# Delta heads with one plain eviction per solved value, keys scaled ahead of the scan, one direction's Y written by ScalarE, and the fourth weight slot used from merge unit three

## The chip, the cores and the metric

The kernel runs on 1 core of one Trainium2 chip. The time is the device time of one execution in microseconds; before the change it is 2467.07 us, the median of 3 runs (2466.01 to 2470.07). The engines are TensorE (PE, with its weight loads PEld), VectorE (DVE), ScalarE (ACT), GpSimd (POOL) and SyncE (SP, which only issues DMAs here). Each works through its own instructions in order, and they meet through semaphores.

## The reference

Two layers of a hybrid encoder over 512 tokens of width 1024. Cut to what matters:

```python
proj = x @ W_in                        # q/k/v/z/beta/decay of 8 delta heads, q/k/v of attention, two gates
q, k = l2norm(silu(conv(q))) * 128**-.5, l2norm(silu(conv(k)));  v = silu(conv(v))
# per head, once forward and once backward over the tokens, in chunks (the reference: 64, the kernel: 128)
g      = cumsum(g) ;  decay[i,j] = exp(g_i - g_j) for i >= j
lmat   = strict(beta_i * (k_i . k_j) * decay) + I
t_inv  = inverse(lmat)
u, w   = t_inv @ (beta * v), t_inv @ (beta * exp(g) * k)
for each chunk:
    v_new = u - w @ S
    o     = (exp(g) * q) @ S + ((q @ k.T) * decay) @ v_new
    S     = exp(g_last) * S + (exp(g_last - g) * k).T @ v_new
o = rms_norm(o_fwd + o_bwd) * norm_w * silu(z)
attn = banded_attention(rope(q_sw), rope(k_sw), v_sw, sinks)
merged = sigmoid(gate_A) * (o @ W_A) + sigmoid(gate_B) * (attn @ W_B)
x = layer_norm(alpha * x + merged @ W_out)
x = layer_norm(alpha * x + swiglu(x))
```

All of it is fp32. The kernel works out the chunked form with chunks of 128 tokens, so 4 chunks.

## The kernel before

**Stages.** Per layer: projection and convolution of the delta heads' q, k and v (to about 191 us in layer 0), the eight delta heads one after the other (191 to 574 us, and 1408 to 1794 in layer 1), the 16 attention blocks (to about 748), the merge of both branches (8 weight units), the output projection with its norm, gate-up, down, norm. An fp32 product of weights is made of three products of high and low parts: `xh,wh`, `xh,wl` and `xl,wh` (lines 565 to 567).

**Weights.** They come from one stream in units of 512 KB, 150 per layer, in a fixed order. SyncE loads unit after unit into one of three slots; a fourth, spare slot (`w_raw_spare`, with `wh_spare` and `wl_spare`) shares its memory with the probabilities of attention (`pr`, `pT`), so it can't be used from the delta heads to the end of attention. `slot_table()` says at build time which slot each unit gets: the one used longest ago, of four where `wide` holds, else of three. GpSimd splits a loaded unit into `wh` (line 526) and `wl` (line 529). Ahead of the first load into the spare slot SyncE waits for the last product of attention, and only then goes on in the stream.

**A delta head.** `head` exists once for each engine (PE line 796, ACT 1234, DVE 1652). It works on both directions, r = 0 forward and r = 1 backward, with 4 chunks side by side in 512 columns of a PSUM bank. The inverse of the triangular matrix is made in six levels, each doubling the size of the inverted blocks, in fp16, with Y the inverse so far, X its transpose and NA the negated matrix (high part NAh, rest NAl). In a level TensorE multiplies Y with NAh for r = 0 and 1 (line 808), VectorE masks that into V (1685), TensorE makes V X for Y (819) and X V for X (823), and the new Y is evicted by VectorE (1697, block-wise 1694 in levels with small blocks) and the new X by ScalarE (1245, 1242). In level 1 VectorE makes NAl between V and Y (1689). After the six levels Y is corrected once in higher precision (`E`, `y_fix`; VectorE adds it up in YF, line 1712).

Then come the four steps of the scan; in step n the forward direction is at chunk n and the backward one at chunk 3 - n. A step: products of the state with the keys (PE 869), R from them by VectorE (1718), the solved value as YF R (878), which ScalarE evicts twice, as VN with the scale beta (1273), for the products within the chunk (862, with the query matrix QKT), and as VS with the scale `bdl` = beta times decay to the chunk's edge (1276), for the state (890, against the keys `kn`); VectorE updates the state S (1738); the state's product with the queries (896) is evicted by ScalarE as O1 (1284), and VectorE adds both parts of the output (1670, 1677).

**Order around it.** Into the gaps of the heads TensorE puts steps of other products (`fill`, line 708: the projections of z, the gates and attention's q, k, v; one step is eight to a tile). The tables FILL, ORDER, SPOTS and `share()` say which steps stand at which spot ("L1" to "L6" behind the levels, "E", "S0" to "S3" in the scan). ScalarE evicts a finished tile in `fill_out` (line 1089), after levels 2, 4 and 6, behind E and in the steps, and for each tile of attention's q or k it issues four DMAs that turn halves around (1126); VectorE adds the rotary terms (1640) in its own `fill_out`. In layer 0 and 1 alike, the q and k tiles come to ScalarE in head 0 (behind the steps), after level 2 in heads 1, 2, 4, 5 and 7, after level 4 in heads 3 and 6, and after level 6 in head 5.

The same gaps hold the front work of the next head. In the steps ScalarE makes its decays: `egl` (1197) and DT = exp of the decay differences (1199, four pieces a direction), both directions in step 1 (`front_decays`). VectorE makes TMP = DT beta (1563) and NAT = TMP times the key-key product, NAh is its high part by ScalarE, and QKT = DT times the query-key product (1576). TensorE makes the key-key products in step 2 ahead of the state's (760, bank 4) and the query-key products at the end of step 2 (760, bank 5); the latter wait until both directions' DT stand, as the bank held the decays' differences. `front_start` (VectorE) makes the first Y and X and `bdl` for the next head. In the last head of a layer there is no next head, and ScalarE instead normalises the finished outputs: `head_out` (1132) and `z_out` (1139), in pieces between its evictions. Attention starts behind it with its softmax, ahead of which ScalarE does `head_out(7)` and evicts the tile v0.

## Time and profile before

| | before |
|---|---|
| runs, median (lowest to highest) | 2467.07 us (2466.01 to 2470.07) |
| profiled execution, its own time | 2462.6 us |
| span of the profiled execution | 2460.8 us |
| PE busy | 2308.6 us (94%), 13528 matmuls |
| PEld busy | 1848.4 us (75%) |
| DVE busy | 1142.8 us (46%), 2026 instructions |
| ACT busy | 836.4 us (34%), 2250 instructions |
| POOL busy | 1135.5 us (46%), 674 instructions |
| chain that ended last | PE 78%, DVE 14%, ACT 4%, issue 2% |
| read from HBM | 169.94 MB |

The profile is that of one execution. Busy is the time in which an engine works on an instruction; a matmul's weight load overlaps the matmuls before it. The chain that ended last is the work followed back from the last instruction to what released each step: 78% of it are TensorE's own instructions, and VectorE's 14% are places where TensorE waited for VectorE or was released by it. The granted clock is the share of TensorE's full 2.4 GHz that it had in a stretch; 0.5 is 1.2 GHz. In the timeline of the sections below, the idle time of an engine ahead of an instruction stands in square brackets with what ended it; PS is PSUM, and xN says how many instructions one line stands for.

### The profile page before, as it was taken

The page shows a single profiled execution, that of the slowest core. Times are in us where ns is not written, and L with a number is a line of the kernel's source. Part 1 is how long each engine was busy: PE and PEld are TensorE (multiplying, and loading weights), DVE is VectorE, ACT ScalarE, POOL GpSimd, SP SyncE. Part 2 cuts the span into 40 slices and gives each one's busy share as a digit, 9 for nine tenths or more (in the row PEclk, how much of TensorE's full clock was granted, in tenths as well). Part 3 has the DMA queues.
Part 4 walks back from the last instruction along what each step waited for, and adds up shares of the span by engine and source line. Part 5 has one row for each costly group of instructions (what it writes and reads, how often), then busy time and mean ns, then how long its engine had stood idle before and what let it go on. Part 6 is the DMA issues. An engine that isn't in the chain of part 4 may idle for free.

```text
span 2460.8 us, 34274 instructions
## 1 busy us (share of the span) xinstructions
PE 2308.6 (94%) x13528; PEld 1848.4 (75%) x13528; DVE 1142.8 (46%) x2026; ACT 836.4 (34%) x2250; POOL 1135.5 (46%) x674
## 2 busy tenths in 40 slices
PE   8998999998998999999999899998999988999997
PEld 6876777777776788888777777776777777888886
DVE  4567767764443331110255776677544447211103
ACT  3544444455651211110045444444566502111100
POOL 5442323333435556666544432233333265666664
PEclk9999999999999999999999999999999999999999
DMA  4221111111113233232322211111112142323322
GB/s 145 69 77 39 44 52 39 44 52 38 58 44 137 94 94 95 94 94 95 96 97 75 69 42 41 49 45 46 48 35 61 35 149 90 103 95 99 115 94 77
DMA packets 53886, 182.64 MB, mean 74 GB/s; under 512 B 7520, under 2 KB 8160, under 8 KB 53728
## 3 DMA queue, kind: packets, MB, share of 16 engines
q1 hardware_dynamic: 44496, 160.71, 20.5%
q10 hardware_dynamic: 9232, 19.74, 2.6%
q8 instruction: 108, 1.77, 0.3%
q14 instruction: 50, 0.41, 0.1%
HBM read 169.94 MB, written 4.19 MB: 71 GB/s over the span
## 4 chain that ended last, share of the span: by engine, by line
PE 78%; DVE 14%; ACT 4%; issue 2%; DMA 1%; POOL 1%; ACTq 0%; DVEq 0%; SPq 0%; POOLq 0%
PE PS L565 21%; PE PS L567 21%; PE PS L566 21%; DVE Y L1697 3%; PE PS L930 2%; PE PS L997 2%; PE PS L944 1%; ACT DT L1199 1%; PE PS L890 1%; DVE conv_acc L1601 1%; PE PS L808 1%; DVE V L1685 1%; PE PS L819 1%; PE PS L878 1%; DVE Y L1694 1%
## 5 line engine op out<-in xcount | busy, mean ns | idle before, releaser
L526 POOL TENSOR_SCALAR wh<-w_raw 128x1024 fp32r<-128x1024 f32 (+1 forms) x253 | 270.2, 1068 | 1039.0 <-DMA w_raw<-stream 1038.6
L529 POOL TENSOR_TENSOR wl<-w_raw,wh 128x1024 fp32r<-128x1024 f32 (+1 forms) x253 | 607.3, 2400 | 21.1
L565 PE MATMUL PS<-xh,wh 128*128 128x512 f32 x1440 | 600.4, 417 | 16.3 <-DVE conv_acc L1601 4.3
L567 PE MATMUL PS<-xl,wh 128*128 128x512 f32 x1440 | 570.9, 396 | 0.0
L566 PE MATMUL PS<-xh,wl 128*128 128x512 f32 x1440 | 569.0, 395 | 0.0
L565 PEld LDWEIGHTS PS<-xh,wh 128*128 128x128 f32 x1440 | 275.8, 192 | 72.1 <-issue 6.2
L567 PEld LDWEIGHTS PS<-xl,wh 128*128 128x128 f32 x1440 | 274.5, 191 | 61.1
L566 PEld LDWEIGHTS PS<-xh,wl 128*128 128x128 f32 x1440 | 276.3, 192 | 46.8
L1601 DVE SCALAR_TENSOR_TENSOR conv_acc<-PS,cw,conv_acc 128x510 f32<-128x510 f32 x192 | 143.9, 749 | 133.8 <-ACT conv_acc L1168 128.6
L1941 DVE TENSOR_TENSOR hf<-sg,PS 128x512 f32<-128x512 f32 x44 | 30.3, 688 | 354.5 <-PE PS L567 354.5
L1832 DVE SCALAR_TENSOR_TENSOR x<-x,PS 128x1024 f32<-128x1024 f32 x12 | 14.6, 1220 | 268.4 <-PE PS L567 268.4
L526 POOL TENSOR_SCALAR wh_spare<-w_raw_spare 128x1024 fp32r<-128x1024 f32 x48 | 53.7, 1119 | 179.2 <-DMA w_raw_spare<-stream 179.1
L1685 DVE TENSOR_TENSOR V<-PS,lev_mask 128x512 f16<-128x512 f32 x192 | 123.1, 682 | 12.5 <-PE PS L808 9.1
L529 POOL TENSOR_TENSOR wl_spare<-w_raw_spare,wh_spare 128x1024 fp32r<-128x1024 f32 x48 | 116.0, 2417 | 4.0
L1245 ACT CAST X<-PS 128x512 f16<-128x512 f32 x128 | 70.8, 586 | 127.0 <-PE PS L823 116.9
L1412 ACT ACTIVATE hh<-hf 128x512 fp32r<-128x512 f32 x44 | 27.9, 633 | 247.6 <-DVE hf L1941 247.6
L566 PE MATMUL PS<-wh,hl 128*128 128x512 f32 x256 | 100.9, 394 | 0.0
L565 PE MATMUL PS<-wh,hh 128*128 128x512 f32 x256 | 100.9, 394 | 0.0
L567 PE MATMUL PS<-wl,hh 128*128 128x512 f32 x256 | 100.9, 394 | 0.0
L1397 ACT ACTIVATE ln_rs<-ln_rs 128x1 f32<-128x1 f32 x16 | 3.2, 203 | 282.4 <-DVE ln_rs L1855 282.4
L565 PE MATMUL PS<-xh,wh_spare 128*128 128x512 f32 x224 | 90.9, 406 | 5.2 <-issue 4.1
L1697 DVE CAST Y<-PS 128x512 f16<-128x512 f32 x128 | 82.3, 684 | 27.8 <-PE PS L819 27.8
(276 smaller groups left out, 4390.8 us busy)
## 6 DMA issues: line engine op xcount, KB each, us to landing
w_raw<-stream SPq DMA_DIRECT2D x252, 512.0 KB, 3.4
w_raw_spare<-stream SPq DMA_DIRECT2D x48, 512.0 KB, 3.5
x<-x_in ACTq DMA_DIRECT2D x6, 512.0 KB, 8.5
qx<-qx ACTq DMA_DIRECT2D x48, 64.0 KB, 2.0
raw<-raw ACTq DMA_DIRECT2D x32, 64.0 KB, 2.0
ln_g<-ln_rows ACTq DMA_DIRECT2D x4, 512.0 KB, 4.4
ln_b<-ln_rows ACTq DMA_DIRECT2D x4, 512.0 KB, 5.7
x_park<-x ACTq DMA_DIRECT2D x4, 512.0 KB, 4.1
```

The lines of the kernel that those rows point to most:

```text
L526: nc.gpsimd.tensor_scalar(wh[s][:, w], w_raw[s][:, w], 1.0, 1.0, ALU.mult, ALU.mult).then_inc(w_hi_done, 1)
L529: nc.gpsimd.tensor_tensor(wl[s][:, w], w_raw[s][:, w], wh[s][:, w].bitcast(F32), ALU.subtract).then_inc(split_done, 1)
L565: mm(o, ah, bh, start=first, stop=False)
L566: mm(o, al, bh, start=False, stop=False)
L567: return mm(o, ah, bl, start=False, stop=last)
L930: mm(PS[:, half * 2 + t, j * P:(j + 1) * P], qx[part, g * 2 + t, b * P:(b + 1) * P], kz[part, g, (lo + j) * P:(lo + j + 1) * P], start=j = ...
L997: ins = mm(to, v_tok[:, lo + j, g * HD:(g + 1) * HD], of_half, start=j == 0, stop=j == hi - lo - 1)
L1245: copy(X[r][:].rearrange("p c t -> p (c t)"), PS[:, 3 * r + 2, :]).then_inc(x_upd[r], 1)
L1601: STT(conv_acc[s][:, lo:hi], PS[:, s, lo + d:hi + d], w, conv_acc[s][:, lo:hi], ALU.mult, ALU.add).then_inc(conv_step, 1)
L1685: TT(V[r][:], bank(3 * r), rows(y_mask[r][lev]), ALU.mult).then_inc(v_ready[r], 1)
L1697: nc.vector.tensor_copy(Y[r][:], bank(3 * r + 1)).then_inc(y_upd[r], 1)
L1941: TT(hf[j][:], sg[j][:], PS[:, 2 * j + 1, :], ALU.mult).then_inc(ff_h, 1)
```

## The change

- **Slots.** The spare slot may be used from the fourth unit of the merge (`WIDE_FROM`), not from the first. So the first unit of the merge that lies in it is unit 3, and SyncE's wait for the end of attention stands ahead of that load.
- **Values.** ScalarE evicts the solved value once, without a scale (TR), for both uses. Beta goes into the query matrix: QKT is made of TMP (DT beta) in place of DT. As TMP has a minus sign, the output of the first step is negated in its eviction, and later outputs are O1 minus the product. The scale `bdl` goes into the keys: VectorE multiplies the keys of three chunks for each direction (`scaled_keys`), forward into a new buffer `kb`, backward in place in `kn`, behind its `fill_out` of level 6. `bdl` itself is made in level 4 (`edge_scales`), no longer in `front_start`. TensorE waits for the scaled keys at step 0.
- **Y of one direction.** ScalarE writes Y of direction 1 in each level, between its X of direction 0 and X of direction 1; VectorE writes only that of direction 0. NAl is made in `front_start`, no longer in level 1.
- **Decays.** `front_decays` makes direction 0 in step 1 and direction 1 in step 2, behind the evictions of O1. The eviction of filling tiles in step 1 is left out in all but the last head; step 2 takes them.
- **v0.** The filling tile v0 is evicted ahead of the last head's normalisation, not behind it.

```diff
+WIDE_FROM = AT_MERGE * 2 + 3
...
-        wide = u % UNITS >= AT_MERGE * 2 or u % UNITS < WIDE_END
+        wide = u % UNITS >= WIDE_FROM or u % UNITS < WIDE_END
...
@@ PE: head @@
-                            pe.wait_ge(vn_ready[r], n * 4 + step + 1)
+                            pe.wait_ge(tr_out[r], n * 4 + step + 1)
...
-                            mm(PS[:, 2 + r, P:2 * P], QKT[s][r][:, c, :], VN[r][:], start=True,
+                            mm(PS[:, 2 + r, P:2 * P], QKT[s][r][:, c, :], TR[r][:], start=True,
...
-                                pe.wait_ge(vs_ready[r], n * 3 + step + 1)
-                                mm(PS[:, r, P:2 * P], kn[s][:, chunk[r], :], VS[r][:], start=True,
+                                pe.wait_ge(tr_out[r], n * 4 + step + 1)
+                                if step == 0:
+                                    pe.wait_ge(kb_ready[r], n + 1)
+                                keys = kb[:, chunk[0], :] if r == 0 else kn[s][:, chunk[1], :]
+                                mm(PS[:, r, P:2 * P], keys, TR[r][:], start=True,
...
@@ ACT: front_decays, head @@
-                def front_decays(m, t):
-
-                    for r in range(2):
+                def front_decays(m, t, directions=(0, 1)):
+
+                    for r in directions:
...
                     for lev in range(1, 7):
                         for r in range(2):
+                            if r == 1:
+                                act.wait_ge(xv_mm[1], n * 6 + lev)
+                                if lev in BLOCK_LEVELS:
+                                    new = PS[:, 4, :].rearrange("p (c t) -> p c t", c=CHUNKS)
+                                    for a, b in new_blocks(lev, False):
+                                        ins = copy(Y[1][a, :, b], new[a, :, b])
+                                    ins.then_inc(y_upd[1], 1)
+                                else:
+                                    copy(flat(Y[1][:]), PS[:, 4, :]).then_inc(y_upd[1], 1)
                             act.wait_ge(vx_mm[r], n * 6 + lev)
...
-                            if step == 0:
-                                act.wait_ge(bdl_done, n * 2 + r + 1)
-                            A(VN[r][:], PS[:, r, 2 * P:3 * P], ACT.Copy,
-                              scale=ht[s][:, T_BETA, r, c:c + 1]).then_inc(vn_ready[r], 1)
-                            if step < CHUNKS - 1:
-                                A(VS[r][:], PS[:, r, 2 * P:3 * P], ACT.Copy,
-                                  scale=bdl[s][r][:, c:c + 1]).then_inc(vs_ready[r], 1)
+                            copy(TR[r][:], PS[:, r, 2 * P:3 * P]).then_inc(tr_out[r], 1)
...
                             if more:
-                                front_decays(n + 1, 1 - s)
-                            fill_out(ISSUED[h, "S0"])
+                                front_decays(n + 1, 1 - s, (0,))
+                            else:
+                                fill_out(ISSUED[h, "S0"])
...
                         if step == 2:
+                            if more:
+                                front_decays(n + 1, 1 - s, (1,))
                             fill_out(ISSUED[h, "S1"])
...
+                fill_out(ORDER.index(("v", 0, FILL.index(("v", 0)))) + 1)
                 act.wait_ge(rno_dve, l * 4 + 4)
                 head_out(HEADS - 1)
-                fill_out(ORDER.index(("v", 0, FILL.index(("v", 0)))) + 1)
...
@@ DVE: front_qk, front_start, head @@
-                    TT(QKT[t][r][:], DT[r][:], bank(5), ALU.mult).then_inc(qkt_done, 1)
+                    dve.wait_ge(beta_decay, m * 2 + r + 1)
+                    TT(QKT[t][r][:], TMP[r][:], bank(5), ALU.mult).then_inc(qkt_done, 1)
...
                         TT(X[r][:], NAh[r][:], rows(x_mask[r][0]), ALU.mult).then_inc(x_upd[r], 1)
+                        dve.wait_ge(y_upd[r], m * 7 + 1)
+                        TT(NAl[r][:], bank(4 + r), NAh[r][:], ALU.subtract).then_inc(na_lo, 1)
+
+                def scaled_keys(m, t):
+
+                    for r, of, to in ((0, slice(0, CHUNKS - 1), kb[:]), (1, slice(1, CHUNKS), kn[t][:, 1:CHUNKS, :])):
+                        dve.wait_ge(bdl_done, m * 2 + r + 1)
+                        if r == 1:
+                            dve.wait_ge(kb_ready[0], m + 1)
+                        TT(to, kn[t][:, of, :], cols(bdl[r][:, of]), ALU.mult).then_inc(kb_ready[r], 1)
+
+                def edge_scales(t):
                     for r in range(2):
                         edge = P - 1 if r == 0 else 0
-                        TT(bdl[t][r][:], DT[r][:, :, edge], ht[t][:, T_BETA, r, :], ALU.mult).then_inc(bdl_done, 1)
+                        TT(bdl[r][:], DT[r][:, :, edge], ht[t][:, T_BETA, r, :], ALU.mult).then_inc(bdl_done, 1)
...
-                                nc.vector.tensor_copy(o, PS[:, 2 + r, P:2 * P]).then_inc(o_out[r], 1)
+                                TS(o, PS[:, 2 + r, P:2 * P], -1.0, None, ALU.mult).then_inc(o_out[r], 1)
...
-                            TT(o if step < CHUNKS // 2 else OT[r][:], PS[:, 2 + r, P:2 * P], O1[r][:],
-                               ALU.add).then_inc(o_out[r], 1)
+                            TT(o if step < CHUNKS // 2 else OT[r][:], O1[r][:], PS[:, 2 + r, P:2 * P],
+                               ALU.subtract).then_inc(o_out[r], 1)
...
-                                TT(NAl[r][:], bank(4 + r), NAh[r][:], ALU.subtract).then_inc(na_lo, 1)
-                        for r in range(2):
-                            dve.wait_ge(xv_mm[r], n * 6 + lev)
...
+                        dve.wait_ge(xv_mm[0], n * 6 + lev)
+                        if lev in BLOCK_LEVELS:
+                            for a, b in new_blocks(lev, True):
+                                ins = nc.vector.tensor_copy(Y[0][a, :, b], bank(1)[a, :, b])
+                            ins.then_inc(y_upd[0], 1)
+                        else:
+                            nc.vector.tensor_copy(Y[0][:], bank(1)).then_inc(y_upd[0], 1)
+                        if lev == 4:
+                            edge_scales(s)
...
                     fill_out(ISSUED[h, "L6"])
+                    scaled_keys(n, s)
```

## Rows read from the trace of the kernel before

**Rows 1.** Busy time of each engine by stage: us, busy (count), granted clock, DMA share, GB/s
```profile
191.00:574.00 383.00, 350.73 (x2793) 280.35 (x2795) 264.95 (x571) 174.04 (x510) 118.77 (x74) 0.99 0.15 45
...
748.00:757.00 9.00, 1.10 (x5) 0.66 (x4) 0.80 (x2) 0.00 (x0) 3.81 (x3) 0.77 0.95 350
```

**Rows 2.** Who TensorE waited for: us in total, times, longest
```profile
PE PS L565 <- POOL wl_spare L529: 15.9, 2, 8.1
```

**Rows 3.** Timeline, start of the merge in layer 0: start us, duration us, instruction, [idle before <- releaser]
```profile
747.35 0.33 SPq L475 DMA_DIRECT2D w_raw_spare<-stream  x1
...
756.72 0.77 PE L565 MATMUL PS<-swh,wh_spare 128*128 128x512 f32 x1 [7.90 <-POOL wl_spare L529]
...
763.63 0.39 PE L565 MATMUL PS<-swh,wh 128*128 128x512 f32 x1
...
769.12 0.39 PE L565 MATMUL PS<-swh,wh 128*128 128x512 f32 x1
```

**Rows 4.** Timeline, levels 1 to 4 of head 2 in layer 0
```profile
293.86 0.40 PE L819 MATMUL PS<-V,X 128*128 128x128 f16 x4 [0.45 <-DVE NAl L1689]
...
296.48 1.29 DVE L1697 CAST Y<-PS 128x512 f16<-128x512 f32 x2 [0.29 <-PE PS L819]
...
296.70 1.07 ACT L1245 CAST X<-PS 128x512 f16<-128x512 f32 x2 [1.60 <-PE PS L823]
...
297.82 0.23 PEld L808 LDWEIGHTS PS<-Y,NAh 128*128 128x128 f16 x4 [0.37 <-DVE Y L1697]
...
298.29 2.44 ACTq L1126 DMA_DIRECT2D qx<-qx  x4
...
299.51 0.40 PE L819 MATMUL PS<-V,X 128*128 128x128 f16 x4
...
300.78 1.07 ACT L1245 CAST X<-PS 128x512 f16<-128x512 f32 x2 [2.51 <-PE PS L823]
...
302.73 0.40 PE L819 MATMUL PS<-V,X 128*128 128x128 f16 x4 [0.28 <-DVE V L1685]
```

**Rows 5.** Timeline, start of head 1 in layer 0
```profile
241.32 0.50 PE L565 MATMUL PS<-xh,wh 128*128 128x512 f32 x1 [0.57 <-DVEq L1642]
```

**Rows 6.** Timeline, levels 3 and 4 of the last head in layer 0
```profile
541.43 1.05 ACT L1245 CAST X<-PS 128x512 f16<-128x512 f32 x2
...
542.14 0.38 PE L819 MATMUL PS<-V,X 128*128 128x128 f16 x4 [1.51 <-ACT X L1245]
...
542.37 1.28 ACT L1132 ACTIVATE o_dn<-o_dn,rno 128x128 f32<-128x128 f32 x4
...
543.55 0.62 ACT L1139 ACTIVATE raw<-raw 128x512 f32<-128x512 f32 x1
```

**Rows 7.** Timeline, steps 1 and 2 of the scan, head 2 of layer 0
```profile
321.38 0.60 PE L890 MATMUL PS<-VS,kn 128*128 128x128 f32 x4
...
321.82 0.61 PE L896 MATMUL PS<-S,qT 128*128 128x128 f32 x4
...
322.81 1.15 ACT L1199 ACTIVATE DT<-PS,ht 128x128 f32<-128x128 f32 x4
...
324.46 1.05 PE L760 MATMUL PS<-kT 128*128 128x128 f32 x8
...
326.11 1.00 PE L890 MATMUL PS<-VS,kn 128*128 128x128 f32 x4 [0.60 <-ACT VS L1276]
...
327.40 1.06 PE L760 MATMUL PS<-qT,kT 128*128 128x128 f32 x8
```

**Rows 8.** Busy time by engine in stretches of the heads; the column after POOL is TensorE's clock
```profile
226.00:230.00 4.00, 2.76 (x20) 2.38 (x21) 2.52 (x5) 3.20 (x14) 0.52 (x1) 1.00 0.42 131
1443.00:1447.00 4.00, 3.08 (x17) 2.71 (x18) 2.60 (x5) 2.80 (x12) 0.72 (x1) 0.84 0.43 131
...
264.50:268.50 4.00, 3.96 (x19) 3.06 (x19) 0.06 (x1) 0.58 (x1) 0.00 (x0) 0.57 0.00 0
```

**Rows 9.** Line 1557, scaling of the keys: count, duration ns min/median/max
```profile
L1557 DVE TENSOR_TENSOR kn<-raw,rn x16: 679/686/2844, 157.4 to 1721.1; 128x512 f32<-128x512 f32 x16
```

More of the change, by code:

```diff
@@ L240, in trunk @@
         R = [head_buf(f"R{r}", [P, P]) for r in range(2)]
-        VN = [head_buf(f"VN{r}", [P, P]) for r in range(2)]
-        VS = [head_buf(f"VS{r}", [P, P]) for r in range(2)]
+        TR = [head_buf(f"TR{r}", [P, P]) for r in range(2)]
+        kb = head_buf("kb", [P, CHUNKS - 1, P])
         O1 = [head_buf(f"O1{r}", [P, P]) for r in range(2)]
@@ L246, in trunk @@
         egl = [[head_buf(f"egl{s}{r}", [P, CHUNKS]) for r in range(2)] for s in range(2)]
-        bdl = [[head_buf(f"bdl{s}{r}", [P, CHUNKS]) for r in range(2)] for s in range(2)]
+        bdl = [head_buf(f"bdl{r}", [P, CHUNKS]) for r in range(2)]
         assert work[0] <= big + 112 * KB
@@ L386, in trunk @@
         o1_ready = [sem(f"o1_ready{r}") for r in range(2)]
-        vn_ready = [sem(f"vn_ready{r}") for r in range(2)]
-        vs_ready = [sem(f"vs_ready{r}") for r in range(2)]
+        tr_out = [sem(f"tr_out{r}") for r in range(2)]
+        kb_ready = [sem(f"kb_ready{r}") for r in range(2)]
         o_mm = [sem(f"o_mm{r}") for r in range(2)]
@@ L1685, in head @@
                             TT(V[r][:], bank(3 * r), rows(y_mask[r][lev]), ALU.mult).then_inc(v_ready[r], 1)
-                        if lev == 1:
-                            for r in range(2):
-                                dve.wait_ge(na_hi, n * 2 + r + 1)
-                                TT(NAl[r][:], bank(4 + r), NAh[r][:], ALU.subtract).then_inc(na_lo, 1)
-                        for r in range(2):
-                            dve.wait_ge(xv_mm[r], n * 6 + lev)
-                            if lev in BLOCK_LEVELS:
-                                for a, b in new_blocks(lev, r == 0):
-                                    ins = nc.vector.tensor_copy(Y[r][a, :, b], bank(3 * r + 1)[a, :, b])
-                                ins.then_inc(y_upd[r], 1)
-                            else:
-                                nc.vector.tensor_copy(Y[r][:], bank(3 * r + 1)).then_inc(y_upd[r], 1)
+                        dve.wait_ge(xv_mm[0], n * 6 + lev)
[7 more added lines that the diff above has]
+                            edge_scales(s)
                         if lev in (3, 5):
```

2 lines of the change are left out of this document (1 added, 1 removed).

## The prediction

> **What bounds the kernel now.** The first view to read is the busy time of each engine by stage. TensorE is at work almost everywhere; in the delta heads of layer 0 it is busy 350.7 of 383 us, while VectorE and ScalarE have 265 and 174 us of work there, and at the start of the merge it does 1.1 us of work in 9 [rows 1]. So time is to be had only where TensorE stands still, and the second view, who TensorE waited for, says for whom [rows 2]: two stops of 8 us for the spare weight slot, once a layer, are its largest entry by far; the rest are short waits in the heads, for Y, NAl and VS, which are priced below. The third view, the timeline, is then read at the four places that the change touches: the merge, a level of the inverse, the step of the chunk scan with number 2, the last head. What an engine off TensorE's path saves is worth nothing unless one of these waits ends earlier; what is added to ScalarE's in-order stream costs as soon as TensorE waits for something behind it.
>
> **Merge (slots).** Before, the first merge unit is given the spare slot, whose memory attention still uses; SyncE can issue its load only at 747.35, it is split by GpSimd, and TensorE starts the unit at 756.72 after 7.90 us of idling [rows 3]; the wait occurs twice, 15.9 us in all [rows 2]. Behind it the unit runs slowly: its eight products last from 756.72 to 763.63 = 6.91 us, those of the next unit 763.63 to 769.12 = 5.49, so 1.42 us more (the clock, low after the idling). With the change units 0 to 2 go into slots that attention units 13 to 15 leave, and the spare is asked for by unit 3, which is needed three units = 16.5 us after the end of attention; the load and split that took 9.4 us (747.35 to 756.72) fit in. What is late next there: unit 2, whose slot comes free with the last attention unit, 11 us ahead of its use, also more than 9.4. Gain 15.9 + 2 x 1.4 = **-18.7**.
>
> **Levels (Y of direction 1 by ScalarE, NAl earlier).** In a plain level of head 2 (the third) VectorE makes both Y from 296.48 in 1.29 us, so to 297.77, and ScalarE both X from 296.70 in 1.07, also to 297.77 [rows 4]. With the change ScalarE makes X0, Y1, X1 in this order, so Y1 lands where X1 landed: 297.77 again. TensorE's products of direction 1 start at 297.82 in both: worth 0, and X1, .5 later, is covered by the fill product. In level 1 NAl no longer stands between V and Y: TensorE's wait of .45 at 293.86 [rows 4] goes, -.5 per head. But ScalarE also evicts the filling products, and for each q or k tile it then issues four DMAs: 2.44 us from 298.29, so that the next X starts at 300.78 [rows 4]. Y1 of that level now queues behind them: it lands at 300.78 + 1.07 = 301.85, the products at 301.89, and from there to the next X-V products it is 299.51 - 297.82 = 1.69 with two filling steps, 1.00 with the one of this level (a step is 5.49 / 8 = .69): 302.9 against 302.73 before, when VectorE's rotary product was late. ScalarE starts .5 earlier but carries one eviction of .5 (half of 1.07) more, so this holds at the same clock time and the gain of level 1 is eaten. By the order of the filling tiles that is so in heads 1, 2, 4, 5 (after level 2) and 3, 6 (after level 4): net +.1 each; head 5 has a second one after level 6, ahead of the scaled evictions of E, +.5; head 3 begins with ScalarE late, +.2 more. Head 0 has no such tile, but there VectorE works without a break and NAl only changes place: -.1. In head 1 TensorE waits .57 for VectorE's rotary product, at 241.32 [rows 5]; the two NAl now stand ahead of it (as large as the two Y, 1.29 [rows 4]; I take 1.2) and two small bdl of 8 x 128 results leave (.1 each, an estimate): +1.0. Per layer -.1 + 1.0 + .1 x 3 + .3 + .6 = 2.1, **+4**. Bounds: -.5 in each of 14 heads = -7 if ScalarE's queue never binds, +8 if it binds in level 1 too.
>
> **Last head of a layer.** ScalarE also normalises the finished heads there and is the bound: X of level 3 comes at 541.43 and TensorE waits 1.51 for it [rows 6]. Now TensorE also waits for Y1 before it may fill: Y1 lands 541.43 + 1.07 = 542.50, the products are 1.7 later, 544.2 instead of 542.14: +2.1. TensorE is without work for 4 us before that, so I add the slow clock once, 1.4. The missing second evictions give .5 back in step 1. 2 x 3.0 = **+6**. In later levels ScalarE's three evictions (1.5), the normalisation 1.28 and the silu .62 [rows 6] make 3.4 us, just what a level takes (3.22 with one filling step, 299.51 to 302.73; it has two here), so nothing more is lost.
>
> **Steps of the scan.** One eviction instead of two per value: TensorE waits for VS at 326.11 (.60) [rows 7]; in steps 0 and 1 the filling products cover both. What delayed VS in step 2 were the decays of both directions, done by ScalarE in step 1. The change moves those of direction 1 to step 2, behind the evictions of O1, and O1 needs the product of line 896. TensorE's own order is unchanged: line 896, then the query-key products, which wait for both decays. From line 896 (321.82) to the end of direction 0's decays (322.81 + 1.15) it is 2.14 us [rows 7]. After: the key products start at 324.46, the state products .95 later at 325.4 (their length is 1.05, its end overlaps), line 896 .44 behind them at 325.85 (as 321.38 to 321.82 in step 1), decays of direction 1 done at 328.0, query-key products then instead of 327.40. Line 896 ends at 325.85 + .44 = 326.3, so the wait of .6 goes and one of 1.7 comes; the net is +.6, and +.65 with the slow first pair after a wait. 14 heads: **+9.1**. Bounds: +.4 (if the two evictions of O1 overlap more) to +1.2 (heads where VS was hardly waited for).
>
> **The clock.** A wait of 1.7 us at this place may lower TensorE's clock. The rows show both outcomes: the stretch 226 to 230, step 2 of head 0 with TensorE busy 2.76 of 4 us, kept 1.00; the same instructions of layer 1 at 1443 to 1447 have .84, so the clock went down to 1.2 GHz within them; and 264.5 to 268.5 in head 1, with TensorE busy throughout (3.96 of 4) behind a wait, had .57 [rows 8]. The new wait lies between; I take half of the 14 heads, 1.4 each: **+9.8**. Bounds 0 and 20.
>
> **Costs taken as nothing.** The scaling of the keys, two VectorE multiplications of 384 columns (.5 each, three quarters of the .69 of kn [rows 9]), stands where VectorE waits for the fix of Y by TensorE and ScalarE; with that cover gone it costs up to 1.0. Its length isn't sure: kn, with both inputs in SBUF, took 686 ns or up to 2844 [rows 9], when GpSimd was splitting a weight at that time. The Trainium skill (SBUF — State Buffer, Who interferes with whom) says that a VectorE instruction with two SBUF inputs contends with a GpSimd one that reads SBUF, for the whole instruction; the trace agrees, and by it the keys would now and then cost .4 more, 16 heads some +2, which I leave in the range. The edge scales (two of .1 after Y in level 4) hide before V. Minus signs (query matrix from the scaled decays, O1 - PS) change operands, not counts. The filling eviction moved ahead of the last head's normalisation frees TensorE 1.28 us earlier there [rows 6], but the next of its waits, for the values' eviction behind the softmax table, stays: 0 (to -1.3 a layer).
>
> **Sum.** -18.7 + 4 + 6 + 9.1 + 9.8 = +10.2. The profiled execution took 2462.6 (span 2460.8), the median of the runs is 2467.07, 4.5 above: 2472.8 for an execution like the profiled one, **2477** as median.
>
> **Rivals.** (a) *The clock holds in the steps*: no 9.8, 2467.5, the same. For it: most waits of the heads stage pass at 1.00. (b) *Faster, by the clock*: the change removes the waits behind the falls seen before (0.99 over the 383 us of a heads stage [rows 1] is 3.8 us lost a layer, so some 7) and the new waits cause none: 2477 - 9.8 - 7 = 2460. It decides at the stretch behind the query-key products: granted clock 1.00 in all 14 heads. (c) *Faster, by Y*: ScalarE makes Y1 so soon that the gap of .37 before direction 1's products [rows 4] closes in plain levels, 3.5 in 16 heads = -21: 2456. Against it: X0 goes first and the two end together at 297.77; it needs Y1 to land .37 before that. The Trainium skill (VectorE: DVE Perf Modes, Specifications) puts ScalarE closer to PSUM; the pair took 1.07 there against 1.29, so the trace agrees, but the order eats the difference. (d) *Slower*: the clock falls in every head: 2487. (e) *The slots don't do what they say*: the reload of x, 2 MB by its size, which SyncE issues at the same time, makes units 2 and 3 late and the merge waits as before: 2496.
>
> **Numbers.** A measurement of this kernel tells about .2% = 4.9 us from no change. Forecast .33, (a) .24, (b) .13, (c) .10, (d) .15, (e) .05. Faster (b, c) .23, same (a) .24, slower (forecast, d, e) .53. The range reaches from (b), with some of (c), to (d) and the contention of the keys: 2455 to 2492.
>
> **What would show it.** Merge: no wait on a split above 1 us at 748. Levels: Y1 by ScalarE ends with PE's products waiting for it, longest behind DMA issues. Steps: no wait before the state products of step 2, one of 1.7 before the query-key products, released by DT. Clock: .5 stretches behind it in half of the heads. I am wrong if the query-key products start no later than before, or if the heads stage of layer 0 lasts 383 us or less.

## The result and the profile after

| | before | after |
|---|---|---|
| runs, median (lowest to highest), 20 each | 2470.19 us (2465.10 to 2472.88) | 2462.06 us (2456.42 to 2467.08) |
| ratio of the runs, 95% interval | | 0.9974 (0.9967 to 0.9982) |
| profiled execution | 2462.6 us | 2466.46 us |

The change makes the kernel faster by 0.26%, some 6 us by the ratio and 8 by the medians, where 10 slower was forecast. The two profiled executions alone would have said the opposite, 3.9 us slower: the one of before lies under all of its 20 runs (runs of it beside the experiments reached down to 2459.66), the one of after near the upper end of its own (granted clock 0.979 in it, 0.979 to 0.984 in the 20). A pair of traces shows where time goes, to a few microseconds; what the change is worth has to be taken from the runs. Below, "by the traces" or "matched" means that each matmul of one trace is set beside the same matmul of the other and the two start times are compared; "by the runs" means the medians and ratios.

The page of after, its span, busy times and chain:

```profile
span 2464.7 us, 34290 instructions
...
PE 2302.7 (93%) x13528; PEld 1851.2 (75%) x13528; DVE 1122.7 (46%) x1946; ACT 845.4 (34%) x2266; POOL 1145.4 (46%) x674
...
PE 81%; ACT 7%; DVE 7%; ACTq 2%; issue 2%; DMA 1%; POOL 1%; DVEq 0%; SPq 0%; POOLq 0%
```

TensorE has the same 13528 matmuls. Of the chain, VectorE has lost 7 points and ScalarE with its DMA issues has won 5: TensorE now waits for the engine to which Y was given. Who TensorE waited for, after (total us, times, longest), where [rows 2] had the spare slot's split first:

```profile
PE PS L809 <- ACT Y L1250: 34.5, 61, 4.4
PE PS L761 <- ACT DT L1203: 23.8, 16, 1.6
PE PS L809 <- ACT Y L1247: 10.1, 16, 2.0
...
PE PS L820 <- DVE V L1708: 3.3, 3, 1.4
...
PE PS L742 <- DVE kn L1566: 1.5, 1, 1.5
```

The same view of before has these for the waits that went or grew:

```profile
PE PS L808 <- DVE Y L1697: 13.0, 64, 0.3
PE PS L819 <- DVE NAl L1689: 9.4, 15, 1.2
PE PS L741 <- DVE kn L1557: 8.8, 6, 2.0
...
PE PS L819 <- DVE V L1685: 7.1, 15, 1.4
PE PS L890 <- ACT VS L1276: 6.9, 12, 0.6
PE PS L808 <- DVE Y L1694: 3.6, 16, 0.2
PE PS L760 <- ACT DT L1199: 1.6, 2, 0.8
```

Gone: the spare slot 15.9, NAl 9.4, VS 6.9, kn 7.3 of 8.8, V 3.8 of 7.1. New: Y 28.0 more (44.6 against 16.6), the decays 22.2 more, and 1.4 for qn, which TensorE didn't wait for before.

**Merge**, timeline of after, against [rows 3]:

```profile
758.85 0.39 PE L566 MATMUL PS<-swh,wh 128*128 128x512 f32 x1
...
759.48 0.51 SPq L476 DMA_DIRECT2D w_raw_spare<-stream  x1
...
764.34 0.39 PE L566 MATMUL PS<-swh,wh 128*128 128x512 f32 x1
...
770.96 0.47 PE L566 MATMUL PS<-swh,wh 128*128 128x512 f32 x1 [0.96 <-POOL wl L530]
...
776.55 0.39 PE L566 MATMUL PS<-swh,wh_spare 128*128 128x512 f32 x1
```

The first unit follows what was left of the delta heads' branch without a wait and takes 5.49 us (758.85 to 764.34); the spare is used by unit 3, 17 us after its load was issued, and nobody waits for it. What is late next is unit 2, by 0.96. Matching every matmul of the two traces with its counterpart, after is 10.2 us later than before at the end of attention in layer 0 and 1.9 later at 800 us of before; in layer 1 it is 11.6 and 3.1. The merge brings 8.3 and 8.5, some 17 together. At its end the trace of after is 3.9 us behind that of before.

**Heads.** Matched in the same way, the eight heads of layer 0 take 9.2 us more and those of layer 1 7.7. Busy times of the heads stages without their first microseconds, before and then after (columns as in [rows 1]):

```profile
195.00:574.00 379.00, 347.38 (x2767) 278.01 (x2769) 260.95 (x562) 173.02 (x508) 118.77 (x74) 0.99 0.16 46
```

```profile
195.00:582.00 387.00, 344.20 (x2769) 279.31 (x2768) 245.96 (x522) 177.65 (x517) 122.40 (x74) 0.98 0.15 45
```

VectorE has 15 us less to do and ScalarE 5 more, and TensorE takes 8 us longer over the same products. **Steps**, timeline of step 2 in head 2 of layer 0 after, against [rows 7]:

```profile
325.35 0.39 PE L894 MATMUL PS<-TR,kb 128*128 128x128 f32 x2
...
325.80 0.61 PE L900 MATMUL PS<-S,qT 128*128 128x128 f32 x4
...
326.79 1.15 ACT L1203 ACTIVATE DT<-PS,ht 128x128 f32<-128x128 f32 x4
...
328.00 1.16 PE L761 MATMUL PS<-qT,kT 128*128 128x128 f32 x8 [1.59 <-ACT DT L1203]
```

The state's products no longer wait (325.35 where they stood at 326.11), line 896, now 900, stands at 325.80, and the query-key products wait 1.59 us for the decays of direction 1. **Levels**, timeline of head 2, levels 2 to 4, against [rows 4]:

```profile
295.17 0.40 PE L809 MATMUL PS<-Y,NAh 128*128 128x128 f16 x4 [0.21 <-ACT Y L1250]
...
296.12 3.11 ACTq L1130 DMA_DIRECT2D qx<-qx  x4
...
299.76 0.59 ACT L1250 CAST Y<-PS 128x512 f16<-128x512 f32 x1
...
300.40 0.34 PEld L809 LDWEIGHTS PS<-Y,NAh 128*128 128x128 f16 x4 [2.14 <-ACT Y L1250]
```

At 295.17 the plain level: 0.21 of waiting for ScalarE's Y, as long as for VectorE's before. At 300.40 the level behind a q tile: ScalarE issued four DMAs for 3.11 us, evicted X, then Y, and TensorE stood for some 2 us.

**Last head of layer 0.** Before, these products started at 538.79 with 0.20 of waiting, and [rows 6] had 1.51 at the ones behind them:

```profile
546.64 0.59 ACT L1250 CAST Y<-PS 128x512 f16<-128x512 f32 x1
...
547.28 0.61 PE L809 MATMUL PS<-Y,NAh 128*128 128x128 f16 x4 [4.42 <-ACT Y L1250]
```

### The profile page after: what moved, and what is told of

Its sections match the earlier page's. It is cut to its first block, busy times and chain, and to the rows that moved or that the text cites. A ratio compares the mean times of both kernels' runs of the same rounds, so it can differ in the third digit from the quotient of the medians.

```text
span 2464.7 us, 34290 instructions
## 1 busy us (share of the span) xinstructions
PE 2302.7 (93%) x13528; PEld 1851.2 (75%) x13528; DVE 1122.7 (46%) x1946; ACT 845.4 (34%) x2266; POOL 1145.4 (46%) x674
## 4 chain that ended last, share of the span: by engine, by line
PE 81%; ACT 7%; DVE 7%; ACTq 2%; issue 2%; DMA 1%; POOL 1%; DVEq 0%; SPq 0%; POOLq 0%
PE PS L566 21%; PE PS L568 21%; PE PS L567 21%; ACTq L1130 2%; ACT X L1258 2%; PE PS L934 2%; PE PS L1001 2%; PE PS L948 1%; PE PS L809 1%; ACT Y L1250 1%; PE PS L761 1%; DVE conv_acc L1624 1%; PE PS L879 1%; PE PS L820 1%; DMA w_raw<-stream 1%
## 5 line engine op out<-in xcount | busy, mean ns | idle before, releaser
L527 POOL TENSOR_SCALAR wh<-w_raw 128x1024 fp32r<-128x1024 f32 (+1 forms) x255 | 278.5, 1092 | 1138.2 <-DMA w_raw<-stream 1137.8
L566 PE MATMUL PS<-xh,wh 128*128 128x512 f32 x1440 | 604.4, 420 | 23.9 <-DVE xl L1929 5.2
L530 POOL TENSOR_TENSOR wl<-w_raw,wh 128x1024 fp32r<-128x1024 f32 (+1 forms) x255 | 613.6, 2406 | 21.3
L1853 DVE SCALAR_TENSOR_TENSOR x<-x,PS 128x1024 f32<-128x1024 f32 x12 | 14.6, 1220 | 266.9 <-PE PS L568 266.9
L809 PE MATMUL PS<-Y,NAh 128*128 128x128 f16 x768 | 75.7, 226 | 51.9 <-ACT Y L1250 34.5
L1258 ACT CAST X<-PS 128x512 f16<-128x512 f32 x128 | 76.1, 594 | 117.2 <-PE PS L824 95.2
L566 PE MATMUL PS<-wh,hh 128*128 128x512 f32 x272 | 107.3, 394 | 0.0
L568 PE MATMUL PS<-wl,hh 128*128 128x512 f32 x272 | 107.3, 394 | 0.0
L567 PE MATMUL PS<-wh,hl 128*128 128x512 f32 x272 | 107.3, 394 | 0.0
L809 PEld LDWEIGHTS PS<-Y,NAh 128*128 128x128 f16 x768 | 44.9, 99 | 82.8 <-ACT Y L1250 44.9
```

The lines of the kernel that those rows point to most:

```text
L527: nc.gpsimd.tensor_scalar(wh[s][:, w], w_raw[s][:, w], 1.0, 1.0, ALU.mult, ALU.mult).then_inc(w_hi_done, 1)
L530: nc.gpsimd.tensor_tensor(wl[s][:, w], w_raw[s][:, w], wh[s][:, w].bitcast(F32), ALU.subtract).then_inc(split_done, 1)
L566: mm(o, ah, bh, start=first, stop=False)
L567: mm(o, al, bh, start=False, stop=False)
L568: return mm(o, ah, bl, start=False, stop=last)
L809: ins = mm(PS[:, 3 * r, c * P:(c + 1) * P], NAh[r][:, c, :], Y[r][:, c, :], start=True, stop=True)
```

## The experiments

All ratios are of the runs of an experiment to those of the kernel before on the same chip, with the 95% interval. Differences between two of them are given in us of 2467. The two theories at the start: **A**, the slots gain 16 to 19 us and the heads give half of it back, at the two places where TensorE now waits for ScalarE; **B**, the 8 us are all that the slots bring, and the heads are neutral.

### Slots alone

```diff
+WIDE_FROM = AT_MERGE * 2 + 3
-        wide = u % UNITS >= AT_MERGE * 2 or u % UNITS < WIDE_END
+        wide = u % UNITS >= WIDE_FROM or u % UNITS < WIDE_END
```

> The kernel before with the slot rule of the change alone. Theory A (the change is a gain of about 17 in the merge of both layers, and the heads give half of it back): about 17 us under the kernel before, some 2453 where before is 2470, so under the changed kernel as well, and no wait of TensorE for the spare slot's split. Theory B (the 8 us that the changed kernel gains are all that the slots bring, as the load only moves from unit 0 to unit 3, and the heads are neutral): 2462.

Measured: 2448.84 us where before took 2467.12, ratio 0.9935 (0.9923 to 0.9947), 16.0 us less. This edit alone is better than the whole change by 0.0039, 9.6 us. Theory B falls.

### The change without the slots

```diff
-WIDE_FROM = AT_MERGE * 2 + 3
+WIDE_FROM = AT_MERGE * 2
```

> The changed kernel with the old slot rule (spare slot from the first unit of the merge). Theory A: the heads alone cost about 9 us, so some 2479, slower than before by 0.35%. Theory B: as before, 2470. Both waits of 8 us at the merge come back.

Measured: 2477.35 us, ratio 1.0048 (1.0030 to 1.0067): everything but the slots costs 11.8 us (7.4 to 16.5). 16.0 gained and 11.8 lost leave 4.2; the change as a whole measured 6.4 (4.4 to 8.1), which agrees within the intervals. The waits at the merge are back:

```profile
PE PS L566 <- POOL wl_spare L530: 15.8, 2, 7.9
```

### Decays of both directions in step 1

```diff
-                                front_decays(n + 1, 1 - s, (0,))
+                                front_decays(n + 1, 1 - s)
...
-                            if more:
-                                front_decays(n + 1, 1 - s, (1,))
```

> The changed kernel with both directions' decays in step 1 again. Theory A (the query-key products wait for direction 1's decays, 1.6 us in each of 14 heads, and that wait is only owed to the place of these decays): the wait of 23.8 us goes, the state products of step 2 wait .3 for the single eviction instead, so some 17 us less than the changed kernel, 2445. Rival C (the evictions of the value come late behind both decays, as before the change, and TensorE waits there for what it no longer waits for at the end of the step): the waits for the value are 0.6 or more in each head, 6 to 9 us in all, and the gain over the changed kernel is half of it or less, 2453 or more.

Measured: 2444.48 us, ratio 0.9910 (0.9897 to 0.9923), 15.8 us under the changed kernel. As theory A has it. Of TensorE's waits for the decays 1.6 us are left:

```profile
PE PS L761 <- ACT DT L1203: 1.6, 2, 0.8
```

and no wait for TR stands in that list: the value is in time even behind both decays. Two things let it be so, and this run has both: one eviction in place of two, and no eviction of a filling tile in step 1, which stays moved to step 2 here. Before, such an eviction (0.67 us at 324.86 in head 2) stood between the decays and the value in ten of the 14 heads. Moving the decays bought nothing that these two had not bought already.

### Y of both directions by VectorE

```diff
-                            if r == 1:
-                                act.wait_ge(xv_mm[1], n * 6 + lev)
-                                ... (Y[1] by ScalarE)
-                        dve.wait_ge(xv_mm[0], n * 6 + lev)
-                        ... (Y[0] alone)
+                        for r in range(2):
+                            dve.wait_ge(xv_mm[r], n * 6 + lev)
+                            ... (both Y, as before the change)
```

> The changed kernel with the Y of both directions evicted by VectorE again (NAl stays in the front work). Theory A (Y of direction 1 is late only where it stands behind ScalarE's DMA issues and, in the last head, its normalisation; in plain levels both ways end at the same time): TensorE's wait for Y falls from 44.6 to about 17 us as before the change, the waits for V behind it grow by 6, so some 12 to 15 us less than the changed kernel, 2449. Rival D (VectorE, relieved of one Y a level, is what brings the norm of the keys ahead of their turn in time): the wait for kn, which fell from 8.8 to 1.5, comes back and eats half of that, 2455.

Measured: 2452.26 us, ratio 0.9933 (0.9918 to 0.9948), 10.1 us under the changed kernel. Who TensorE waited for:

```profile
PE PS L761 <- ACT DT L1203: 23.9, 16, 1.6
PE PS L809 <- DVE Y L1707: 12.8, 64, 0.2
PE PS L820 <- DVE V L1699: 9.0, 16, 1.4
...
PE PS L742 <- DVE kn L1557: 7.0, 5, 2.0
```

Y falls by 28 us (a second entry for Y has 3.6, as before), V rises by 6, as A has it, and kn comes back with 7.0, as D has it (qn rises from 1.4 to 2.9 as well): both are at work, so the gain is between. This run also speaks on the clock. It keeps all waits of the query-key products (23.9 us), and its heads stage has:

```profile
197.00:574.00 377.00, 340.40 (x2755) 274.28 (x2756) 271.21 (x573) 155.75 (x460) 119.53 (x74) 1.00 0.15 46
```

1.00, not less: these waits don't bring the clock down. The same 14 waits of 1.58 or 1.59 us stand in four traces (after, without the slots, this one, and the decays apart below), and the granted clock falls behind none of the 56. In the trace of after the stretches at 1.2 GHz begin elsewhere. The first column pair is the stretch, the one after POOL is TensorE's clock; first behind the late Y at 300.40, then behind a wait of the query-key products:

```profile
300.50:303.50 3.00, 3.00 (x20) 2.38 (x21) 1.30 (x3) 0.53 (x2) 2.54 (x2) 0.50 0.06 12
326.50:331.00 4.50, 3.00 (x25) 3.01 (x26) 2.75 (x10) 2.57 (x11) 0.00 (x0) 1.00 0.00 0
```

### Both undone

The two edits above together.

> The changed kernel with both directions' decays in step 1 and both Y evicted by VectorE: what is left of the change are the slots, the single eviction with scaled keys, NAl in the front work and v0's place. If the two costs stand apart (16 for the decays, 8 for Y), it takes 2467 - 31 = 2436 where before takes 2467. Rival: they share one cover, as VectorE's backlog reaches the end of the steps when it has both Y and the earlier decays to serve: no better than the version with the decays together, 2444.

Measured: 2432.28 us where before took 2469.34, ratio 0.9848 (0.9833 to 0.9863), 31.1 under the changed kernel. The two costs add (15.8 + 10.1 = 25.9); they don't share a cover. That the sum is 5 more is within the intervals.

### NAl early, alone

The kernel before with the slots and the two lines that make NAl moved into `front_start`.

> The kernel before with the slots and with NAl made in the front work, nothing else. The waits for NAl are 9.3 us in 14 places; they go. Head 1 is to be watched: there two NAl stand ahead of VectorE's rotary product. Theory A (they go and 2 x 1.0 comes in head 1): 7 less than the version with the slots alone (2448.8), 2442. Rival: the time goes into waits for V and for the filling bank in the next level, 2447.

Measured: 2447.75 us, ratio 0.9912 (0.9897 to 0.9927), 5.7 under the slots alone, with intervals that touch. Between theory and rival, nearer the theory; the 9.3 us of waits for NAl are gone, and those for kn are 10.5 instead of 9.3.

### The values' part alone

The version with both undone, with NAl in level 1.

> The version with both undone, and NAl in level 1 as before: what is left of the change are the slots, the single eviction with scaled keys, and v0's place. The waits for the scaled values were 7.0 us in 12 places of step 2; with one eviction less ahead they end .6 earlier. Theory A: 6 less than the slots alone, 2443. Rival F (the scaling of the keys, two VectorE instructions ahead of the corrected Y, takes it back, as a wait for YF at the values' products): 2448.

Measured: 2442.13 us, ratio 0.9883 (0.9866 to 0.9899), 12.8 under the slots alone, twice what was expected. In the matched traces the state products come 14.6 us earlier in sum, 6.4 of that go into a wait for VectorE's update of the state behind them, and 2.7 into one for YF, which VectorE now makes behind the scaled keys. So rival F is there, but with a small part of the gain. Not all of the 14.6 is the single eviction's: this version also has the filling tile's eviction out of step 1. In heads 0 and 4 of both layers, which have no such tile, the state products of step 2 gain 0.63 to 0.65 us each, in the other ten heads 1.12 to 1.15, so some 5 us belong to the moved eviction. That was read from the traces; no run has the one without the other. In these traces the heads of both layers are 8.2 us shorter, less than the runs say; the rest is not placed.

### Decays apart, alone

The kernel before with the slots and with direction 1's decays behind O1 of step 2.

> The kernel before with the slots and with direction 1's decays moved behind O1 of step 2, nothing else: two evictions of each value as before. Theory A (a wait of 1.6 us before the query-key products in each of 14 heads, whatever the evictions are; the wait for the scaled value goes too, since no decay of direction 1 stands ahead of it): +23 - 7 = 16 minus what the state update then waits less, so some 10 to 15 over the slots alone, 2461. Rival G (the wait for the scaled value stays, as it came from the double eviction and not from the decays): +20 or more, 2470.

Measured: 2463.90 us where before took 2468.50, ratio 0.9979 (0.9968 to 0.9989), 10.9 over the slots alone. Matched with these: 24.6 us more before the query-key products, 14.2 less at the state's. The wait for the value goes with either edit, since either takes work from ahead of it (in this run the filling tile's eviction still stands in step 1); the change did both and paid for one of them in vain. The heads stage has clock 0.99 here with all of these waits, as before.

### Y shared

Decays together; `r == 1 and more and lev not in (3, 5)` for ScalarE's Y, and VectorE makes Y of direction 1 in levels 3 and 5 and in the last head of a layer.

> Decays together in step 1; Y of direction 1 by ScalarE in levels 1, 2, 4 and 6, by VectorE in levels 3 and 5 (behind ScalarE's DMA issues) and throughout the last head of a layer. Theory A (ScalarE's Y costs only behind DMA issues and the normalisation; elsewhere it is free, and by it the keys' norm is ready when TensorE turns the keys): both the waits for Y (45 to about 20 us) and those for kn (7 in the version with Y by VectorE to about 2) are small, 2432, some 4 under the version with both undone. Rival E (the keys' norm is late or in time for another reason, as the work VectorE does behind levels 3 and 5): waits for kn of 7 to 9 us, 2437.

Measured: 2425.21 us, ratio 0.9817 (0.9800 to 0.9835), 7.6 under the version with both undone and 39 under the changed kernel: the best of the series. TensorE's waits:

```profile
PE PS L809 <- ACT Y L1250: 11.1, 42, 1.5
...
PE PS L809 <- DVE Y L1721: 4.4, 22, 0.2
PE PS L809 <- DVE Y L1718: 3.6, 16, 0.2
...
PE PS L742 <- DVE qn L1564: 1.4, 1, 1.4
```

Y costs 19.1 in all, near the 16.6 from before the change, and the wait for kn is gone. Matched with the version with both undone, kn gives 7.4 us back in the heads, V 3.3 and YF 2.5, and Y takes 3.1.

### v0 as before

`fill_out` of v0 behind `head_out(7)` again, on the version with Y shared.

> The version with Y shared, and v0 evicted behind the last head's normalisation as before the change. Theory A (its place brings nothing, as TensorE next waits for something else at the start of attention): 2425, the same. Rival H (it brings the 1.3 us of the normalisation in each layer): 2428.

Measured: 2425.05 us, ratio 0.9824 (0.9803 to 0.9845) against 0.9817. The intervals are too wide to tell A from rival H, which would be 3 us; the matched traces can. With v0 behind, TensorE waits 3.1 us longer before the transposes of the output (line 719) and 3.0 less before those of line 725 behind them. The place of v0 moves a wait and brings nothing, as A has it.

### The spare slot from unit one

`WIDE_FROM = AT_MERGE * 2 + 1` on the version with Y shared.

> The version with Y shared, the spare slot used from the second unit of the merge in place of the fourth. Theory A (a unit in the spare slot is ready 9.4 us after the end of attention and a unit lasts 5.5, so the second one makes TensorE wait 9.4 - 5.5 = 4 us in each layer): +8, 2433, with a wait for the spare slot's split of 4 us twice. Rival I (the load of unit 1 is no longer slowed by others and comes in 5.5): 2425.

Measured: 2431.25 us, ratio 0.9850 (0.9832 to 0.9868), 8.1 more than with unit three. The wait is smaller than worked out. In the matched traces the merge units start 4.2 us later for the wait and lose 2.1 more behind it, at the low clock:

```profile
745.00 0.79 PE L566 MATMUL PS<-swh,wh_spare 128*128 128x512 f32 x1 [2.63 <-POOL wl_spare L530]
```

2.63 here, 5.3 in both layers, where 8 was expected as waiting alone; its first product takes 0.79, at the low clock, where one at full clock takes 0.39. What decides is how many units stand ahead of the spare one.

### The keys ahead of the small copy

Why is the wait for kn gone when VectorE makes one Y less? It is no question of the 0.4 us of an eviction: in head 1 of layer 0 kn itself takes 2.83 us before and 0.68 after. VectorE and GpSimd there, before:

```profile
260.05 1.04 POOL L526 TENSOR_SCALAR wh<-w_raw 128x1024 fp32r<-128x1024 f32 x1 [3.15 <-DMA w_raw<-stream]
261.04 0.68 DVE L1557 TENSOR_TENSOR qn<-raw,rn 128x512 f32<-128x512 f32 x1
261.18 2.76 POOL L529 TENSOR_TENSOR wl<-w_raw,wh 128x1024 fp32r<-128x1024 f32 x1
261.64 2.83 DVE L1557 TENSOR_TENSOR kn<-raw,rn 128x512 f32<-128x512 f32 x1
```

and after:

```profile
260.75 0.68 DVE L1566 TENSOR_TENSOR qn<-raw,rn 128x512 f32<-128x512 f32 x1
260.85 2.57 POOL L527 TENSOR_SCALAR wh<-w_raw 128x1024 fp32r<-128x1024 f32 x1 [3.91 <-DMA w_raw<-stream]
261.35 0.68 DVE L1566 TENSOR_TENSOR kn<-raw,rn 128x512 f32<-128x512 f32 x1
261.95 0.55 DVE L1606 TENSOR_TENSOR kb<-kn,bdl 128x384 f32<-128x384 f32 x1
262.60 1.22 DVE L1606 TENSOR_TENSOR kn<-kn,bdl 128x384 f32<-128x384 f32 x1
```

Before, VectorE comes to qn and kn when GpSimd is already in its split, and kn lasts as long as the second half of it. After, qn begins 0.10 us ahead of the split, and it is GpSimd that is held up: its first half ends at 263.42, 0.92 us behind kb's end (262.50), so it stood until VectorE's third multiplication was done, though kn and kb both began after it. Only the fourth, in place in kn, takes longer than its usual 0.56. The order changed from both sides: qn starts 0.29 us earlier than before, and the split 0.80 later, as it waits for its load to land. That gave the test: bring qn and kn forward by putting VectorE's copy of 128 x 40 behind them, in the version with both undone.

```diff
-                    nc.vector.tensor_copy(ht[t]..., tab[...]).then_inc(head_cols, 1)
                     for u, dst in ((0, qn), (HEADS, kn[t])):
                         ...
+                    nc.vector.tensor_copy(ht[t]..., tab[...]).then_inc(head_cols, 1)
```

> The version with both undone (2432 where before takes 2469), and VectorE's small copy of the head's factors (128 x 40, 0.76 us there, .17 elsewhere) placed behind the scaling of qn and kn instead of ahead of it. Theory A (kn takes 2.84 us in three heads because it starts .46 us after GpSimd has begun the second half of a weight's split, and with kn begun before that split it takes .68): the waits of TensorE for kn fall from 6.7 to 2 or less, 5 us less, 2427. Rival J (kn is slow for what it reads and writes, at any time, or the split that comes first is held up by VectorE instead and costs TensorE the same): waits for kn as before, 2432.

Measured: 2435.48 us, ratio 0.9875 (0.9858 to 0.9891), not faster than the version with both undone (0.9848), if anything 6.7 us slower, with intervals that touch. Theory A failed: the waits for kn fell only from 6.7 to 5.9. The trace says how:

```profile
259.76 1.04 POOL L527 TENSOR_SCALAR wh<-w_raw 128x1024 fp32r<-128x1024 f32 x1 [3.90 <-DMA w_raw<-stream]
259.91 1.43 DVE L1553 TENSOR_TENSOR qn<-raw,rn 128x512 f32<-128x512 f32 x1
260.88 2.67 POOL L530 TENSOR_TENSOR wl<-w_raw,wh 128x1024 fp32r<-128x1024 f32 x1
261.26 2.85 DVE L1553 TENSOR_TENSOR kn<-raw,rn 128x512 f32<-128x512 f32 x1
```

qn starts 0.15 us behind the split instead of 0.10 ahead, is itself stretched from 0.68 to 1.43, and so kn meets the second half again. An earlier start did not remove the collision, since GpSimd still came first. Where the time went is seen in the matched traces: the heads of layer 0 are 3.1 us shorter than with both undone, and ahead of the heads of layer 1 2.8 are lost again, where TensorE waits 4.1 instead of 2.0 for a convolution of VectorE; this loss was not followed further. Kn is not slow by itself: the median of its 16 is 0.69 before [rows 9] and 0.68 after. That the order of the starts decides is read from these three traces; a run that turns round nothing but this order wasn't made.

## Why the prediction was wrong

The forecast was 10 us slower, and the kernel is 6 to 8 faster; 2462 lies inside the range, 7 us above its lower end, with a chance of .24 given to no change and .23 to faster. The two steps that failed are the clock (+9.8 for a fall that didn't come) and the waits for kn (taken as nothing, and 8.6 us shorter). Point by point:

- **Merge, -18.7: right.** -16.0 by the runs, some -17 by the traces. Unit 2 was named as the next to be late with enough time in hand; it is late by 0.96 in layer 0, and once that in each layer is about the difference between 18.7 and 17.
- **Levels, +4, and last head, +6: right in kind, low in size.** The plain level is worth 0, as said. By head, before to after, the five levels ahead of the last one take +0.2 in heads 4 and 5 of layer 0 (said: +0.1) and +1.2 in head 1 (+1.0), but +2.1 in head 2 of layer 0 and +2.4 and +2.2 in heads 3 and 5 of layer 1, where the clock fell behind the late Y. Over the 14 heads they take +8.4, and the last heads +4.0 and +3.5 (+3.0). What was too small is the price of a level behind the DMAs, where Y came 1.2 to 2.1 later and half a microsecond of it was won back if the clock stayed up. By the runs Y of direction 1 costs 10.1 (net of what it gives back below) and NAl brings 5.7.
- **Steps, +9.1: right in the trace, high in the runs.** The query-key products were put at 328.0, with a wait of 1.7 before them; they stand at 328.00 with 1.59. In the sum, 24.4 us come before them (two low-clock places included) and 15.7 go at the state's, +8.7. By the runs the single eviction, with the filling tile's eviction gone from step 1, brings 12.8, and the decays cost 10.9 (alone) or 15.8 (with the rest), so the two together are -2 to +3. The prediction blamed VS's lateness on the decays alone; the filling tile's eviction stood there too, for up to 0.5 us in ten heads. Why the runs give this part more than the 8.2 us of its trace is open: in steps 0 and 1 the state products take the same time with it and without it (0.56 and 0.55).
- **The clock, +9.8: the step that failed.** It assumed that the new wait before the query-key products lowers TensorE's clock in every second head. With all 14 of these waits the heads stages keep 1.00 (Y by VectorE) and 0.99 (decays apart, as before), and behind none of the 56 in four traces does the clock fall. Rival (a), the clock holds in the steps, was right on this. The clock did fall oftener in the profiled execution of after (0.98 against 0.99), each time beside a wait of 1.6 to 4.4 us for Y. Counted without the waits, TensorE's products at the low clock cost some 11 us there and 6 before, 5 more; that is part of the +8.4 and +7.5 above, at another place than the one the prediction priced.
- **Costs taken as nothing: the step that left something out.** The waits for kn were known (kn up to 2844 ns, [rows 9]) and booked only as a risk of the new key scaling, +2. But what VectorE saves in the levels moved kn out of the collision: -8.6 us in the traces in front of its transposes (8.8 to 1.5 in the waits, with 1.4 new for qn), +5.5 back in the waits for kn with Y on VectorE, 7.6 by the runs between the versions with both undone and with Y shared. The stretched instruction is now the in-place scaling of the keys (up to 2.56 us at 457.55 and 1683.42 of after), which stands in VectorE's wait for the fix of Y, as the prediction had said of it. So the order of kn and the split, before and after the change, had to be worked out; the prediction used the stretched length alone. The Trainium skill (SBUF — State Buffer, Who interferes with whom) has such a pair contend, and gives the whole instruction to whichever was issued first while the other stands still. The traces agree that one of the two stands still, in both orders (kn 2.83 us behind the split, GpSimd 2.57 behind qn). They don't agree on who is next: in after, kn and kb began behind the waiting split and went ahead of it.
- **The sum.** For the heads it had 4 + 6 + 9.1 + 9.8 = +28.9. The matched traces give 8.4 for the levels, 7.5 for the last heads, 8.7 for the steps and -8.6 for kn, +16.0 of a measured +16.9 (9.2 and 7.7); the runs give +11.8 (7.4 to 16.5). With the merge at -16.8 the two stages come out even in the traces, and after's trace ends 3.9 us behind; by the medians it is 8.1 ahead. The step from the profiled execution to the median (4.5) was taken from three runs; over 20 it is 7.6 before and -4.4 after. That the two failed steps, 9.8 and 8.6, make up the distance from +10.2 to -8.1 is therefore luck: other terms were off too, and so was this step.
- **The signs named for being wrong didn't catch it.** The query-key products do start later, at 328.00 instead of 327.40, and the heads stage of layer 0 lasts 392 us, not 383 or less. Both signs look at the terms that came out right; none looked at kn, and the one for the clock, 0.5 stretches behind the products in half of the heads, stood only in the list of what would show the forecast.
- Rivals: (b) and (c) named faster, by the clock and by an earlier Y. Neither is what happened: Y lands no earlier, and the clock isn't higher. (e) fell with the first run. (d) fell with (a)'s reason.

## What to carry to other kernels

Give work to the less busy engine only where nothing long stands ahead of it in that engine's order: Y on ScalarE was free in plain levels and cost 1 to 4 us behind four DMA issues or a normalisation, and choosing by level (0.9817 against 0.9910 for all levels on ScalarE and 0.9848 for none) beat both rules. Against none the gain came by way of the waits for kn, not of those for Y. When two edits cure the same wait, time each alone, as the second may only bring its cost (here the decays, 11 to 16 us). And when an instruction of an engine off the path is at times four times as long as usual, ask what moving it by half a microsecond would do, in both directions.

## What was not expected of the hardware

- A VectorE multiplication of 128 x 512 with both inputs in SBUF takes 0.68 us, or 2.83 when it falls into the second half of GpSimd's split of a weight (2.4 us by itself, 2.76 then); where VectorE's instruction began first, 0.10 us ahead, GpSimd's first half took 2.57 instead of 1.04, VectorE's two took 0.68 each and a third behind them (kb) its usual 0.55, and only the fourth was stretched, to 1.22. A copy of 128 x 40 took 0.76 or 0.81 instead of 0.17 in such a place.
- Waits of 1.6 us before the query-key products left TensorE's clock at 1.00 in 14 heads of four kernels; the stretch behind a wait of 2.0 us for a late Y ran at 0.50. The length of the wait alone doesn't decide: with the decays together the same level of head 2 waited 1.93 us, at 299.98, and the clock stayed at 1.00; a wait of 1.62 for Y in after (1563.86) had 0.50 behind it and one of 1.61 there (1548.88) 1.00. What decides was not tried.
- Four DMA issues of ScalarE took 2.44 us in one trace and 3.11 in the other at the same place; single issues range from 0.51 to 1.66.
